# Turning of the expert table moved from a stage of its own to between the products of the mixer stages

**Profiler page.** One profiled execution on the slowest core, in us unless ns is written; L12 is line 12 of the kernel. 1 busy time (PEld: TensorE's weight loads), 2 busy tenths in 40 slices (PEclk: granted clock), 3 DMA queues, 4 the chain that ended last, 5 costly groups with the idle time before them and its releaser, 6 DMA issues. The chain is left out here.

```text
span 4094.9 us, 35994 instructions
## 1 busy us (share of the span) xinstructions
PE 2890.1 (71%) x11910; PEld 1773.5 (43%) x11910; DVE 2063.7 (50%) x4600; ACT 807.1 (20%) x2120; POOL 1614.9 (39%) x1578
## 2 busy tenths in 40 slices
PE   5555557876967577788888758687836777777775
PEld 5454552665857222333333328477832222222222
DVE  2222222247668764444444453666788444444445
ACT  2222221223222111111111122412311111111111
POOL 0000000010000677777777740000027777777774
PEclk7777778977978799999999989688879999999998
DMA  9999997510032799999999973001249999999996
GB/s 412 426 427 427 427 426 301 200 43 2 2 115 108 291 366 388 410 410 411 410 411 406 408 292 128 2 2 57 89 150 352 372 396 409 408 408 409 408 407 269
DMA packets 286747, 1206.60 MB, mean 295 GB/s; under 512 B 35291, under 2 KB 37979, under 8 KB 241763
## 3 DMA queue, kind: packets, MB, share of 16 engines
q0 software_dynamic: 221184, 805.40, 50.2%
q1 hardware_dynamic: 45204, 258.21, 15.9%
q10 hardware_dynamic: 20176, 140.68, 8.2%
HBM read 1061.53 MB, written 142.64 MB: 294 GB/s over the span
## 5 line engine op out<-in xcount | busy, mean ns | idle before, releaser
L1751 PE MATMUL acc<-exp_uv,exp_diag 128*128 128x512 f32 x3072 | 1466.0, 624 | 625.3 <-ACT exp_diag L1720 625.2
L1620 DVE CUSTOM_DVE_ANT_0 exp_uv<-exp_uv,h_tok 128x1024 f32<-128x1024 f32 x768 | 941.0, 1226 | 1002.9 <-DMA exp_uv<-u_rows,exp_eid 1001.3
L1751 PEld LDWEIGHTS acc<-exp_uv,exp_diag 128*128 128x128 f32 x3072 | 578.6, 197 | 1501.3 <-issue 1501.2
L1587 POOL DMA_INDIRECT exp_uv<-u_rows,exp_eid x768 | 774.6, 1009 | 1092.6 <-DVE exp_eid L1695 826.1
L1587 POOL DMA_INDIRECT exp_uv<-in_v,exp_eid x768 | 801.9, 1044 | 234.1 <-issue 234.1
L263 PE MATMUL relay_bank<-ident,ring 128*128 128x128 f32 x2048 | 357.8, 348 | 272.1 <-DMA ring<-in_u 266.0
L263 PEld LDWEIGHTS relay_bank<-ident,ring 128*128 128x128 f32 x2048 | 319.3, 182 | 310.3 <-DMA ring<-in_u 304.2
L1729 ACT ACTIVATE exp_gel<-exp_dot 128x2 f32<-128x2 f32 x384 | 78.1, 203 | 1737.1 <-DVE exp_dot L1620 1737.1
L251 DVE COPY relay_rows<-relay_bank 128x512 f32<-128x512 f32 x256 | 165.3, 686 | 468.3 <-DMA u_rows<-relay_rows 458.7
L599 POOL TENSOR_TENSOR att_conv_z<-pT 128x768 f32<-128x768 f32 x2 | 3.6, 1798 | 997.9 <-POOLq L98 997.9
L1720 ACT ACTIVATE exp_diag<-ident,exp_w 128x128 f32<-128x128 f32 x768 | 259.9, 386 | 0.4 <-issue 0.2
(11 more groups left out here) (297 smaller groups left out, 2586.6 us busy)
## 6 DMA issues: line engine op xcount, KB each, us to landing
ring<-in_u SPq DMA_DIRECT2D x128, 1024.0 KB, 16.6
u_rows<-relay_rows ACTq DMA_DIRECT2D x128, 1024.0 KB, 13.4
ring<-in_w_ada SPq DMA_DIRECT2D x48, 1024.0 KB, 7.7
ring<-in_w_in SPq DMA_DIRECT2D x20, 1024.0 KB, 4.9
ring<-in_wq SPq DMA_DIRECT2D x16, 1024.0 KB, 8.5
exp_uv<-u_rows,exp_eid POOLq DMA_INDIRECT x768, 6.6
exp_uv<-in_v,exp_eid POOLq DMA_INDIRECT x768, 6.6
ring<-in_w_out SPq DMA_DIRECT2D x8, 1024.0 KB, 4.7
```

What stands on the lines that cost most here:

```text
L1587: nc.gpsimd.indirect_dma_start(buffer_of(n)[:, half * D:half * D + D], None, table, bass.IndirectOffsetOnAxis(eid[:, t, k:k + 1], 0)).then ...
L1620: V.tensor_tensor_reduce(buffer_of(n)[:, 0:D], buffer_of(n)[:, 0:D], h_tok[:, t, :], 1.0, 0.0, ALU.mult, ALU.add, dot[:, j % 8, n % G:n % ...
L1751: ins = nc.tensor.matmul(acc[2 * t + h][:, :], diag[:, n % DIAGS, :], buffer_of(n)[:, D + 512 * h:D + 512 * h + 512], start=(k == 0), stop ...
```

**Timings so far.**

| what | value |
| --- | --- |
| median of three runs | 4103.02 us |
| the profiled execution itself | 4096.66 us, its span 4094.9 us |
| mean granted TensorE clock | 0.887 of full speed |
| busy in the span: PE, DVE, POOL, ACT | 71%, 50%, 39%, 20% |
| DMA traffic | 1206.60 MB, mean 295 GB/s |
| relay | 0.74 to 641.83 us |
| begin | 641.83 to 762.46 us |
| layer 0: project, attention, rwkv, output, scoring | 762.46 to 1316.44 us |
| layer 0: experts and finish | 1316.44 to 2454.00 us |
| layer 1: project to scoring | 2454.00 to 3007.96 us |
| layer 1: experts and finish | 3007.96 us to the end |

**Reference program.**

```
h = x * (1 + scale1) + shift1
x = LayerNorm(ALPHA * x + gate1 * W_out[attn | rwkv7 | shortconv](h W_in))
h = x * (1 + scale2) + shift2
x = LayerNorm(ALPHA * x + gate2 * PEER(h))

# PEER, per token: 8 heads, top 16 of 128*128 experts by a product key
e   = ids of the chosen experts                      # 128 per token
act = gelu(einsum('thkd,td->thk', u_tab[e], xt))     # rows of u, one per expert
out = einsum('thkd... g * act, v_tab[e]')            # rows of v
```

**Change tried.** The stage `relay` goes. The table is turned in halves of 128 x 1024 floats (0.5 MB), 128 halves per layer, layer 0's during begin and its mixers, layer 1's during its own project to scoring. For it there are four half places for what comes in and three for what goes out (`rows_buffers`, one buffer per layer, later reused for the inputs of the last norm) and two PSUM banks; therefore `Stage` has 6 banks by default in place of 8. ACT issues the loads and the stores and makes all the copies; TensorE transposes between its products. A call names how many halves follow:

| where | halves per layer |
| --- | --- |
| begin, after each product from the fourth on | 21 (layer 0 only) |
| project, after each of 20 blocks (ACT: two after each pair) | 20 |
| attention: 2 after scores, 1 after values | 9 |
| rwkv: 1 after each gram group, 2 after each level, 2 after GW, H, EF and QZ, 1 in each scan step of direction 0 | 48 |
| output: 1 after each of the first 8 products (ACT: all 8 ahead of the first root) | 8 |
| scoring: 1 after each of 16 query blocks | 16 |
| scoring, at its end: what is left | 6 in layer 0, 27 in layer 1 |

To make room the rwkv tensors M and GW lie in the ring. So project no longer prefetches W_out; SP loads it in rwkv after the QZ group of direction 1. In output, the gates and the second row of the norm share space with mixT and are loaded only when the last low part of mixT is made.

```diff
-def relay(c): ...
+def rows_load(c, act, m):
+    j = m % NK
+    act.dma_start(c.rows.came_in[:, m % ROWS_IN, :], c.dram["u"][m // NK, j // 2, :, (j % 2) * D:(j % 2 + 1) * D]).then_inc(
+        c.rows_came[m % ROWS_IN], 16)
+def rows_store(c, act, m):
+    act.wait_ge(c.rows_free[1], m + 1)
+    act.dma_start(c.u_rows[m // 2, :, (m % 2) * D:(m % 2 + 1) * D], c.rows.turned[:, m % ROWS_OUT, :]).then_inc(
+        c.rows_kept[m % ROWS_OUT], 16)
+def rows_pe(c, pe, count):
+    r = c.rows
+    for m in range(r.by_pe, min(r.by_pe + count, r.end)):
+        pe.wait_ge(c.rows_came[m % ROWS_IN], 16 * (m // ROWS_IN + 1))
+        for q in range(2):
+            if m > 0:
+                pe.wait_ge(c.rows_free[q], m)
+            for k in range(4):
+                f = 4 * q + k
+                ins = c.nc.tensor.transpose(r.bank[q][:, k * P:(k + 1) * P], r.came_in[:, m % ROWS_IN, f * P:(f + 1) * P], c.ident[:, :])
+            ins.then_inc(c.rows_full[q], 1)
+    r.by_pe = min(r.by_pe + count, r.end)
+def rows_act(c, act, count):
+    r = c.rows
+    for m in range(r.by_act, min(r.by_act + count, r.end)):
+        if m > r.first:
+            rows_store(c, act, m - 1)
+        if m >= ROWS_OUT:
+            act.wait_ge(c.rows_kept[m % ROWS_OUT], 16 * (m // ROWS_OUT))
+        for q in range(2):
+            act.wait_ge(c.rows_full[q], m + 1)
+            c.nc.scalar.copy(r.turned[:, m % ROWS_OUT, 512 * q:512 * q + 512], r.bank[q][:, :]).then_inc(c.rows_free[q], 1)
+        if m + ROWS_IN < r.end:
+            rows_load(c, act, m + ROWS_IN)
+    r.by_act = min(r.by_act + count, r.end)
...
 class Stage:
-    def __init__(self, c, ctx, name, turns, semaphores, banks=8):
+    def __init__(self, c, ctx, name, turns, semaphores, banks=6):
...
 # project, ACT
                     if m + 2 < N_PIN:
                         split_high(c, s, act, AT_IN, m + 2, ws, at("proj", 2 * m + 1))
+                    rows_act(c, act, 2 * IN_PROJECT)
 # project, TensorE
                     weight_blocks_times_h(c, s, pe, n, at("proj", n), ws, hs)
+                    rows_pe(c, pe, IN_PROJECT)
...
 # rwkv, TensorE: after the 8 turns of a level
+                        rows_pe(c, pe, IN_LEVEL)
 # output, ACT
                 split_rows_high(c, s, act, mixT, hs, [1, 2])
+                rows_act(c, act, 2 * N_POUT * IN_OUT)
...
 # scoring, ACT, at its end (TensorE likewise)
+                rows_act(c, act, NK)
+                rows_end(c, act)
```

More of the change, by code:

```diff
@@ L29 @@
 NK = 128
+EXPERTS = NK * NK
 PH = 8
@@ new lines, with rows_buffers @@
+class Rows:
+    pass
+ROWS_IN, ROWS_OUT = 4, 3
+def rows_buffers(c, l, ctx, banks):
+    r = Rows()
+    r.whole = ctx.enter_context(c.nc.sbuf_tensor(f"rows{l}", [P, ROWS_IN + ROWS_OUT, D], F32))
+    r.came_in, r.turned = r.whole[:, 0:ROWS_IN, :], r.whole[:, ROWS_IN:ROWS_IN + ROWS_OUT, :]
+    r.bank = [banks.enter_context(c.nc.psum_tensor(f"rows{l}_bank{i}", [P, 512], F32)) for i in range(2)]
+    r.first, r.end = l * NK, (l + 1) * NK
+    r.by_pe = r.by_act = r.first
+    c.rows = r
+def rows_load(c, act, m):
+    j = m % NK
+    act.dma_start(c.rows.came_in[:, m % ROWS_IN, :], c.dram["u"][m // NK, j // 2, :, (j % 2) * D:(j % 2 + 1) * D]).then_inc(
+        c.rows_came[m % ROWS_IN], 16)
@@ new lines, in rows_begin @@
+def rows_begin(c, act):
+    for m in range(c.rows.first, c.rows.first + ROWS_IN):
+        rows_load(c, act, m)
+def rows_store(c, act, m):
[14 more added lines that the diff above has]
+    r.by_pe = min(r.by_pe + count, r.end)
@@ L268, in begin, with rows_end @@
+def rows_end(c, act):
+    rows_store(c, act, c.rows.end - 1)
+    for i in range(ROWS_OUT):
+        act.wait_ge(c.rows_kept[i], 16 * len(range(i, c.rows.end, ROWS_OUT)))
 def begin(c):
@@ L1830, in build @@
         c = make_core(nc, ctx, dram)
-        relay(c)
-        begin(c)
         for l in range(DEPTH):
-            with ExitStack() as mid:
-                pT = mid.enter_context(nc.sbuf_tensor(f"pT{l}", [P, N_IN, TOK], F32))
-                mixT = mid.enter_context(nc.sbuf_tensor(f"mixT{l}", [P, KD, TOK], F32))
-                rw = rwkv_tables(c, l, mid)
-                with ExitStack() as until_attention:
-                    att = attention_tables(c, l, until_attention)
-                    project(c, l, pT, att, rw)
-                    attention(c, l, pT, mixT, att)
-                rwkv(c, l, pT, mixT, rw)
-                output(c, l, pT, mixT)
-            with ExitStack() as mid:
-                sb = lambda name, shape, dt=F32: mid.enter_context(nc.sbuf_tensor(f"{name}{l}", shape, dt))
-                h_tok = sb("h_tok", [P, TILES, D])
-                top, idx = sb("top", [P, TILES, 2 * PH, TOPK]), sb("idx", [P, TILES, 2 * PH, TOPK], U32)
-                scoring(c, l, h_tok, top, idx)
-                acc = [mid.enter_context(nc.psum_tensor(f"acc{l}_{i}", [P, 512], F32)) for i in range(6)]
-                late = norm_inputs(sb("late", [P, NORM_IN]))
-                experts(c, l, h_tok, top, idx, acc, late)
-                finish(c, l, acc, late)
```

162 lines of the change are left out of this document (88 added, 74 removed).

**Effect.** Run time went down by 7.6%.

Median of four runs 3793.01 us (3786.59 to 3801.14), beside 4103.88 us (4100.72 to 4106.84) for the kernel before: ratio 0.9244, 95% interval 0.9224 to 0.9263. The profiled execution took 3786.59 us, its span 3784.8, 310.1 less than the span of before. The two intervals do not meet, so two comparisons of the same pair of kernels differ by half a per cent, and the time saved is known no better than 7.1 to 7.6%. Ratios are formed from fast runs alone: one execution of transposes_twice (4281.59 us, granted clock 0.727) and one of before (4562.04 us, 0.622) were slow.

A forecast was written before the change was run, and what follows sets the result against it. Relay was taken as bound by DMA, most mixer stages by PE. Span 4094.9 less relay's 641.1 plus 355 for the turning gave 3808.8, hence a median of 3817 us; range 3745 to 3925 (8 in 10).

The forecast's parts named there:

- the sum's own range: Whole kernel: the range given to the summed terms alone, 3775 to 3865 us; chance 0.60.
- The new wait: Where two halves stand together, PE waits for ACT to empty the two banks; 2.15 us a pair, more in project.
- rival 1: Cheaper: PE never waits for ACT's copy; project 20, levels 18, attention 0, begin 20; 3734 us; chance 0.14.
- Attention: Nine halves a layer, five exposed at 1.6 us, those behind scores of tiles 1 and 2 covered: +8 a layer.
- rival 5: Halves are left to the end of scoring because a count per call runs dry; no change; chance 0.01.
- Scoring's end: Six halves left in layer 0, +9 us; 27 in layer 1 at 2.5 us by traffic, +64 us.
- Begin: 21 halves, PE's way and the traffic called level, one wait of 4 us: +28 us (bounds 20 and 45).
- Output: Eight halves a layer, with the first root late behind them on ACT: +14 us a layer (bounds 8 and 25).
- the late gates are covered: In output, gates land some 12 us after the last low part, while PE is still in tile 1: covered.
- The clock as it is: PE's granted clock was left unchanged, expected at 0.9 or more in project and scoring; attention might gain.
- Rivals 3 and 4: Clock in mixers and scoring falls to 0.78, 3932 us, chance 0.11; or stays at 1.2 GHz, 4355 us, chance 0.04.
- Rival 2: Paced by transfer: late loads make each exposed half cost 2.5 us; 4041 us in full, half 3929; chance 0.10.

The follow-up runs named there:

- transposes_twice: The changed kernel with each half's eight transposes done twice over into the same banks; 3948.56 us, ratio 0.9649 to the kernel before.
- project_order: The changed kernel with ACT evicting one of each pair's two halves ahead of the high part in project; 3734.89 us, ratio 0.9131 to the kernel before.
- values_none: The changed kernel with no halves behind attention's values, those moved to the end of scoring; 3799.04 us, ratio 0.9285 to the kernel before.
- transfers_small: The changed kernel with halves' transfers cut to a sixteenth except a layer's first four loads, u rows gathered from the v table; 3775.00 us, ratio 0.9221.
- all_at_end: The changed kernel with all halves but begin's turned at the end of each layer's scoring; 4067.71 us, ratio 0.9937 to the kernel before.

**Why the prediction was right, step by step.**

The time was inside the sum's own range, 24 us (0.6%) below the number. The way it came there was right: relay goes whole, and what comes back is PE's time with a wait for ACT. That the number came so near is luck in part. Of the 24 us, 15.5 are the experts, whose scatter no term foresaw, and in the rest two wrong counts cancel. Its terms, against the first profile:

| step | predicted | measured |
| --- | --- | --- |
| relay goes | -641.1 | -641.1 |
| begin, 21 halves | +28 | +26.6 |
| project, layer 0 / 1 | +46 / +46 | +46.4 / +50.5 |
| attention | +8 / +8 | +22.1 / +22.5 |
| rwkv | +43 / +43 | +43.0 / +44.1 |
| output | +14 / +14 | +14.8 / +15.0 |
| scoring with its end | +25 / +80 | +10.5 / +51.0 |
| experts and the end of a layer | 0 / 0 | -9.7 / -5.8 |
| sum | -286.1 | -310.1 |

- *The new wait* was right in place and mechanism: two banks, one copying engine, and the high part ahead of the copies. A level repeats every 10.37 us against 10.2. Project's pair was given 13.2 (its terms 1.91, 0.4 and 0.54 make 2.85 and not 2.95, a slip of 0.1 us) and alternated between 14.3 and 12.9. The sum held although it left out that the clock falls behind every other wait. project_order shows rival 1's value for project (20) to be what the work itself costs: 18.8 and 20.4 us.
- *Attention* failed on a count. The calls behind the values (L658 and L764) stand inside the loop over the four head pairs (`for bb`), so a tile has four halves there and the stage 18, not 9; my table of the change ahead has the same error, and so have rival 5's counts (131 and 110 places, not 122 and 101). I had five exposed at 1.6 us; values_none shows twelve exposed at 1.9 and six covered, those behind tile 0's scores too. The price was low for two reasons. I took the 4.83 us for 24 transposes for the low clock, but the granted clock there was 0.57 on the mean; at 1.2 GHz eight take 1.94 to 1.97. And I had no term for ACT's copies ahead of the probabilities.
- *Scoring's end* failed with it. With nine more halves turned earlier in each layer, layer 0 used 13 of its 16 places and had nothing left, layer 1 had 18 left and not 27. Their price was right: 2.5 us each at the transfers' pace, as transfers_small shows from the other side. Against their terms attention has 29 us too many and scoring 43 too few, which largely cancel: a right sum from two wrong counts, and that is luck. The rest is scoring's price: 10.5 us for 13 halves, 0.8 each and not 1.0.
- *Begin*: of the two terms that I called level, PE's decides; without the halves' traffic the stage is as long (transfers_small), and with their transposes doubled it grows to 163.1 us. The first wait, given 4 us, was 1.6.
- *Output*: the sum held, but the step "the late gates are covered" did not. They came 16 us after the last low part, not 12, and DVE waited for them all that time; they tie with the late root. all_at_end, with no half in output, puts their own price at 1.6 and 3.4 us at most.
- *The clock as it is*: it held in sum. Granted were 0.91 and 0.89 in project, 0.88 in rwkv and 0.93 in layer 0's scoring, against 0.94, 0.85 and 0.91; attention rose from 0.62 to 0.77. Rivals 3 and 4 had no ground. By the Trainium skill (TensorE: Matmul & The Clock Gate, section "PE-mode transpose"), transposes alone don't bring the full clock. The traces disagree: 26 us of nothing else on PE ran at 1.00 in transfers_small, and 240 us of the same work, with ACT waiting for stores, at 0.63 in all_at_end, which is above 0.5 too.
- *Rival 2* fell with transfers_small, save at layer 1's end. *Rival 1*'s 3734 is near what project_order reached (3734.89), but from other terms: its value for project came true once ACT's order was changed, as its own "against" said, while its values for attention (0), begin (20) and levels (18) did not.

**What to carry to other kernels.**

Work that waits for transfers can be strewn between another stage's products at the price of its engine time alone, but only if its buffers are emptied before the engine comes back: write down what stands ahead of the emptying copy on its engine, and put nothing there that waits for the same product. The same holds the other way: such a copy should not stand ahead of one that the stage itself waits for, as in attention. One piece at a time costs its own length (0.8 to 1.0 us here); two in a row over one pair of banks cost the handshake as well. Before pricing a scattered call, count how often its loop runs, from the instruction counts of a trace if there is one.

**What was not expected of the hardware.**

- TensorE given twice the transposes behind the values of attention's tile 0 took no longer (16 in 1.97 us where 8 had taken 1.97): the stage's granted clock rose from 0.77 to 0.91.
- The same wait of 2.62 us cost 4.2 us in one pair of project (14.31 against 10.13) and 2.8 in the next (12.92): in every other pair the transposes and products behind it ran at the low clock for a while.
- The gathers of the experts took 1127.8 to 1141.0 us in layer 0 and 1076.5 to 1096.6 in layer 1 over the fourteen profiles, with as many gathers in each: more scatter than any mixer stage showed.
